# Attention items of a hybrid decoder step: where the merge's gate products stand in TensorE's order

### What is the reference?

```python
# per block of 128 queries, 8 heads in 2 groups, head size 64
p_c = masked_softmax(qg @ kc, valid_c)      # compressed keys, 32 of them
p_s = masked_softmax(qg @ ks, causal)       # selected blocks
p_w = masked_softmax(qg @ k_win, window)    # the last 512 positions
out = g0 * (p_c @ vc) + g1 * (p_s @ vs) + g2 * (p_w @ v_win)
...
merged = sigmoid(parts['ga']) * (y_a @ w_proj_a) + sigmoid(parts['gb']) * (y_b @ w_proj_b)
```

### Which lines change?

Before, the first product of a step stands ahead of the step's transposes and the second, if there is one, behind its scores. After, all products of a step stand behind its scores, ahead of the products with the values.

```diff
             for n, (j, k, e) in enumerate(items):
                 extra = gate_products(n)
-                for x in extra[0:1]:
-                    gate_product(*x)
                 att_T(n)
                 if n + 2 < NI:
                     if items[n + 2][1] is None:
                         att_q(j + 1)
                     att_S(n + 2)
-                for x in extra[1:2]:
+                for x in extra:
                     gate_product(*x)
                 if n and items[n - 1][2] == 1:
                     att_PV(n - 1)
```

### Where does the old version spend its time?

The page is one execution under the profiler, slowest core; times in us unless marked ns, Lnnn a source line. Parts: engine busy times, 40 slices in busy tenths (PEclk is TensorE's granted clock), DMA queues, the critical chain, the costliest instruction groups (busy, mean ns, idle before and its releaser), DMA issues.

```text
span 2152.5 us, 28133 instructions
## 1 busy us (share of the span) xinstructions
PE 2053.8 (95%) x11199; PEld 1572.0 (73%) x11199; DVE 776.1 (36%) x1450; ACT 478.7 (22%) x878; POOL 389.1 (18%) x447
## 2 busy tenths in 40 slices
PE   4999999998999999899999998899999999999998
PEld 2555577775555555566677676799999999988875
DVE  3111233475656656542201246511111111235354
ACT  4000010133443434210200035411111111123232
POOL 0000021132222222223000044200000000145553
PEclk9999999998999999999989999999999999999999
DMA  9233100013000000455423345211111211234453
GB/s 361 101 139 115 37 21 20 21 42 114 11 11 11 11 1 11 125 155 144 116 75 92 98 139 195 73 55 40 53 46 40 59 40 40 83 133 166 148 187 107
DMA packets 172906, 184.86 MB, mean 86 GB/s; under 512 B 9861, under 2 KB 143085, under 8 KB 172334
## 3 DMA queue, kind: packets, MB, share of 16 engines
q1 hardware_dynamic: 172782, 183.11, 26.9%
HBM read 170.74 MB, written 16.53 MB: 87 GB/s over the span
## 4 chain that ended last, share of the span: by engine, by line
PE 88%; DVE 5%; DMA 3%; ACT 2%; issue 1%; POOL 1%; SPq 0%; ACTq 0%; DVEq 0%; POOLq 0%
PE ps L2508 23%; PE ps L2041 14%; PE ps L2418 12%; PE ps L2460 4%; PE ps L2288 4%; PE ps L2462 4%; PE ps L2461 4%; PE ps L2278 3%; PE ps L2239 3%; PE ps L2256 3%; DMA arena<-in_w_ada 1%; PE ps L1991 1%; POOL arena L950 1%; DVE arena L563 1%; DMA arena<-in_w_out 1%
## 5 line engine op out<-in xcount | busy, mean ns | idle before, releaser
L2508 PE MATMUL ps<-h_hi,wup_hi 128*128 128x344 f32 x1056 | 338.9, 321 | 6.2 <-issue 4.2
L2508 PE MATMUL ps<-h_lo,wup_hi 128*128 128x344 f32 x1056 | 339.5, 322 | 0.0
L2508 PE MATMUL ps<-h_hi,wup_lo 128*128 128x344 f32 x1056 | 339.3, 321 | 0.0
L2041 PE MATMUL ps<-arena,hT 128*128 128x386 f32 (+2 forms) x1152 | 321.4, 434 | 5.7 <-DVEq L1370 4.8
L2041 PEld LDWEIGHTS ps<-arena,hT 128*128 128x128 f32 x1152 | 215.2, 190 | 101.6 <-issue 16.6
L981 POOL CAST ra_hi<-arena 128x384 fp32r<-128x384 f32 (+1 forms) x90 | 52.4, 582 | 853.8 <-PE ps L2508 464.7
L2508 PEld LDWEIGHTS ps<-h_hi,wup_hi 128*128 128x128 f32 x1056 | 199.8, 189 | 7.0 <-issue 6.1
L2508 PEld LDWEIGHTS ps<-h_lo,wup_hi 128*128 128x128 f32 x1056 | 199.5, 189 | 0.0
L2508 PEld LDWEIGHTS ps<-h_hi,wup_lo 128*128 128x128 f32 x1056 | 199.4, 189 | 0.0
L2460 PE MATMUL ps<-rw_hi,ra_hi 128*128 128x512 f32 x480 | 190.1, 396 | 9.0 <-DVE arena L1822 7.0
L2462 PE MATMUL ps<-rw_lo,ra_hi 128*128 128x512 f32 x480 | 189.1, 394 | 0.0
(11 more groups left out here) (413 smaller groups left out, 2523.5 us busy)
## 6 DMA issues: line engine op xcount, KB each, us to landing
hT<-in_w_down SPq DMA_DIRECT2D x65, 512.0 KB, 3.2
arena<-in_w_ada SPq DMA_DIRECT2D x12, 2048.0 KB, 10.7
arena<-in_w_up SPq DMA_DIRECT2D x44, 512.0 KB, 4.6
arena<-in_w_out SPq DMA_DIRECT2D x24, 512.0 KB, 4.0
arena<-in_w_in SPq DMA_DIRECT2D x19, 512.0 KB, 4.5
arena<-in_cache_cmp_kv SPq DMA_DIRECT2D x64, 128.0 KB, 2.1
arena<-in_cache_slc_kv SPq DMA_DIRECT2D x128, 64.0 KB, 1.9
arena<-in_w_in SPq DMA_DIRECT2D x4, 1544.0 KB, 12.0
```

The source lines that it names most:

```text
L2041: ins = nc.tensor.matmul(ps[:, bank, 0:width], hT[:, k, n * P:(n + 1) * P], w[:, k, 0:width], start=(k == 0), stop=(k == KD - 1))
L2508: ins = nc.tensor.matmul(ps[:, bank, 0:TG], w[:, k0 + k, :], h[:, k, toks], start=(k == 0 and j == 0), stop=(k == KD - 1 and j == 2))
```

### What were the times without the change?

| what | value |
|---|---|
| time, median of 3 runs | 2160.23 us (2153.45 to 2160.66) |
| the profiled execution's own time | 2154.57 us |
| its span in the trace | 2152.5 us |
| TensorE busy | 2053.8 us, 95% of the span |
| VectorE, ScalarE, GpSimd busy | 776.1, 478.7, 389.1 us |
| share of TensorE in the chain that ended last | 88% |

### What happened to the run time?

The kernel needs nearly the same time, 0.35% more.

The changed kernel took 2165.35 us (median of 7 runs, 2160.64 to 2171.85), the kernel before 2159.95 us beside it (7 runs, 2153.45 to 2161.38). The ratio over all runs is 1.0035, with a 95% interval of 1.0021 to 1.0049: slower by some 7.5 us (the two medians alone lie 5.4 us apart), clear of noise, and less than 0.5%. The profiled execution has a span of 2163.8 us against 2152.5 us.

The account below looks back on a forecast made before the run. The prediction took TensorE to bound the changed stage, with no work removed. It put the sum of effects at 0 to 3 us either way and forecast 2160 us, between 2148 and 2171.

Parts of the forecast that it names:

- their order does not alter the sum: Between an item's scores and the next transposes: values (1.46 us) and gate product (0.68 us) take the same time in either order.
- the case held likeliest: Whole kernel: a change within 0.5% either way, chance 0.74.
- The shifted product: In each chain of eight products, one item of seven loses a product of cover, another gains one: 0 to 3 us either way.
- The strongest way to slower: In each of 18 chains, transposes without a product ahead wait as long as a product, 0.84 us: 15 us, 2175 us.
- The later values: Products with the values come one product later; their eviction, asked for an item later, should not notice.

### Why was the prediction wrong?

**The main cause.** The changed kernel took 2165.35 us where the kernel before took 2159.95 us, ratio 1.0035, and most of that is one more change of shape on TensorE for most pairs of items. Gate products and transposes use the full 128x128 array, scores 64 of its rows, products with the values 64 of its columns. Before, the order was scores, values, product, transposes: the shape changes behind the scores, behind the values and behind the transposes. After, it is scores, product, values, transposes: it changes behind each of the four. The change behind the scores costs the same on either side (0.95 us from the scores' start to the values before, and to the product after). A product runs as two passes. Where full work follows it, the next weight load runs alongside the last pass and the next matmul starts 0.289 us after that pass began. Where values follow, it starts 0.383 us after, 0.094 us later. And where transposes follow values, the second transpose comes 0.165 us after the first instead of 0.109 us, 0.056 us later. Together that is 0.15 us, and one pair of items took 4.00 us instead of 3.85 us.

The traces were compared in steps, from the first transpose of one item to that of the next. The 122 steps of the stage that ran at full clock (2.4 GHz) in both lose 5.85 us net. With only the shift of the products to other steps, and the old neighbours, such steps lose 1.4 us. The other 4.4 us are the order: 33 steps with values and one product lose 0.094 us each (3.1 us), 51 steps that begin with transposes behind values some 0.06 us each (2.9 us), and 16 steps with values and two products, which now stand together, gain 0.10 us each (1.7 us).

It was shown from four sides. With each product in the gap between scores and transposes that it had before, but ahead of the values, the kernel took 2169.66 us, while the transposes' wait for GpSimd stayed at 5.9 us; of the 8.5 us that its steps lost at full clock, 3.7 us were waits of products that came too soon for their bank, and 4.8 us the order. With the shift alone the kernel took 2162.24 us. With the semaphore waits moved away from between product and values (one run, 2163.34 us), the 0.38 us stayed. With the product written as two halves of 64 columns (one run, 2153.42 us, yet 3.0 us above the kernel before at full clock), they fell to 0.289 us and the transposes behind such products paid instead. The Trainium skill, "TensorEngine Tiling (Array Packing)", section "Key Properties", says that a change of tiling mode, not of the tile alone, drains TensorE. This trace agrees: the weight load of the values began only 0.381 us after the product's last pass began, that of transposes in the same place within 0.002 us.

**The step that failed** is "their order does not alter the sum": the prediction took durations that the profile showed between particular neighbours (0.68 us for a product ahead of transposes, 1.46 us for values behind scores) and kept them when the neighbours changed. The 1.46 us held. The 0.68 us became 0.77 us, and the transposes became 0.05 us longer. Beside it the prediction allowed 0 to 3 us either way for the shifted products; the whole change became about 7.5 us (ratio 1.0035, interval 1.0021 to 1.0049). The time, 2165.35 us, lies within the range given, 2148 to 2171 us, and the change within 0.5%, the case held likeliest; that is the width of the range and not the reasoning, which had nothing that makes the kernel slower in every pair of items.

**The shifted product.** It was said that one item in seven loses a product that stood ahead of its transposes and covered their wait, and that another gains one, at little cost. That was right, mechanism and size: the wait for GpSimd rose from 6.0 to 9.1 us, but the item with two products in a row gives part of it back, and the shift alone cost 1.4 us at full clock.

**The strongest way to slower**, that all 18 chains wait out a whole product (15 us), did not come about: at full clock the idle time before the transposes grew by some 0.77 us in four steps, by 0.37 and 0.29 us in two more, shrank by 0.21 us in three, and stayed in the rest.

**The later values** were expected to go unnoticed, and did: no wait of the products with the values is listed in the stretch of 495 to 878 us.

**The clock** was not thought of. The steps touched by the lower clock, at the start of the stage and at the borders of the head pairs, added 2.9 us to the profiled execution. It stood there for 44 us of the stage, before for 38 us. Over all runs the mean granted clock was 0.9769 after and 0.9780 before; a line through all runs puts 6.4 us on the kernel at equal clock and about 2 us on the clock. These runs are of different sessions, so that split is an estimate. Whether the new order itself lowers the clock stays open.

### What carries over to other kernels?

On an engine that is bound by its own order, a duration read from a timeline belongs to a pair of neighbours, not to an instruction: before moving a group, look up in the same trace what each new neighbour costs. On TensorE keep products of one shape of the array together, and put filler of full width beside other work of full width. Filler that covers a wait of some tenths of a us is worth moving only if the move adds no such passage, and comparing two traces step by step finds losses of 0.05 us that the matmuls' waits and busy times did not show here.

### What did the runs show of the hardware?

- A full-width f32 product of 344 columns takes 0.289 us from the start of its last pass to a next full-width matmul, 0.383 us to a 64-column one. Written as two 64-column halves side by side it shows the opposite: 0.289 us to 64-column work and 0.383 to 0.390 us to transposes.
- This costs no idle time that is listed for the matmuls: the one before it is shown as running for 0.452 us in either case. The starts tell it, and the rows of the weight loads, where 0.48 us of idle time stand ahead of the values' loads.
- Two traces of the kernel before agree to 0.01 us in each of 122 steps at full clock, while its whole runs differ by 11 us (2152.81 to 2163.87 us) and follow the granted clock (0.975 to 0.980).
- Putting all products behind the values gave the shortest steps of the kernels with whole products (1.6 us under the kernel before at full clock) and still a slower kernel (1.0033), since the granted clock averaged 0.9742. In its trace it was at the lower level longer at the start of the stage and at the borders of the head pairs; what in the order brings that about was not found, and a second trace of that kernel was not taken.
